# Attention on eight cores: the scores of a diagonal unit ahead of the step's projection on TensorE

## The diff under test

Where the unit `s + 5` is a diagonal unit, TensorE does its scores ahead of the tasks of `plan.main[s]`, and not behind them. In all other steps, and on all other engines, the order stays.

```diff
@@ -406,6 +406,7 @@
         first = lambda u: units[u][2] == 2 * units[u][1] + 1
         last = lambda u: units[u][2] == 0
+        diagonal = lambda u: units[u][2] == 2 * units[u][1]
         masked = lambda u: units[u][2] >= 2 * units[u][1]
@@ -706,8 +707,10 @@
                     i.then_inc(s_av, 1)
-                part(plan.main[s])
                 u = s + 5
+                scores_first = u < n and diagonal(u)
+                if not scores_first:
+                    part(plan.main[s])
                 if 0 <= u < n:
@@ -737,6 +740,8 @@
                     out_b(ps[:, jo, :], 3, jo, range(7))
+                if scores_first:
+                    part(plan.main[s])
```

## What the kernel has to compute

```python
def stick_breaking_attention(q, k, v):
    ...
        z = jnp.einsum('bhqd,bhkd->bhqk', qb, kb) * inv_sqrt_d
        qpos = q0 + jnp.arange(Q_BLOCK)[:, None]
        kpos = jnp.arange(kend)[None, :]
        mask = kpos < qpos
        log_beta = jax.nn.log_sigmoid(z)
        log_1m_beta = jnp.where(mask, log_beta - z, 0.0)
        suffix = lax.cumsum(log_1m_beta, axis=3, reverse=True) - log_1m_beta
        a = jnp.where(mask, jnp.exp(log_beta + suffix), 0.0)
        outs.append(jnp.einsum('bhqk,bhkd->bhqd', a.astype(vb.dtype), vb))
    ...

def stick_breaking_layer(x, c, k, v, mod_w, mod_b, norm_g, w_qz, w_out):
    ...
    q, z = jnp.split(proj, 2, axis=-1)
    o = stick_breaking_attention(split_heads(q), k, v)
    ...
    o = o * jax.nn.silu(z)
    return x + gate[:, None, :] * (o @ w_out)
```

## Where the time went without the edit

| | before |
|---|---|
| time, median of 3 runs | 1137.02 us (1134.56 to 1239.96) |
| profiled execution: its span, slowest core | 1136.3 us |
| TensorE matmuls busy | 968.2 us (85%) |
| VectorE busy | 903.7 us (80%) |
| ScalarE busy | 780.4 us (69%) |

### Profiler output for the unedited kernel

One profiled execution on the slowest core, in us unless ns is written; L12 is line 12 of the kernel. 1 busy time (PEld: TensorE's weight loads), 2 busy tenths in 40 slices (PEclk: granted clock), 3 DMA queues, 4 the chain that ended last, 5 costly groups with the idle time before them and its releaser, 6 DMA issues.

```text
span 1136.3 us, 19272 instructions; the slowest of 8 cores (1126.1 to 1136.3 us)
## 1 busy us (share of the span) xinstructions
PE 968.2 (85%) x6112; PEld 408.5 (36%) x6112; DVE 903.7 (80%) x1531; ACT 780.4 (69%) x935; POOL 99.9 (9%) x111
## 2 busy tenths in 40 slices
PE   0379979899899877888998988989989999888886
PEld 0035434334344444323333433433334334332222
DVE  0553778788556555999999999999999999978886
ACT  0225414326545326899999999998999998976783
POOL 0023201111165000000000000000000000000000
PEclk9989989989999989999999999999999999999998
DMA  8979973565040012020001020020020020102013
GB/s 207 223 180 173 233 229 121 160 193 158 0 75 1 1 19 38 1 38 1 2 3 36 2 35 4 1 38 1 2 38 1 1 39 1 20 1 75 35 40 148
DMA packets 27490, 73.13 MB, mean 64 GB/s; under 512 B 2176, under 2 KB 2176, under 8 KB 27392
## 3 DMA queue, kind: packets, MB, share of 16 engines
q1 hardware_dynamic: 19904, 48.83, 13.6%
q0 software_dynamic: 7488, 23.07, 11.7%
HBM read 84.47 MB, written 8.39 MB: 82 GB/s over the span
## 4 chain that ended last, share of the span: by engine, by line
PE 48%; ACT 17%; DVE 13%; issue 13%; DMA 8%; DVEq 0%; ACTq 0%; SPq 0%
PE ps L655 11%; PE ps L617 8%; DMA xT_sb<-modT 5%; ACT scratch_sb L877 5%; PE ps L562 4%; PE ps L692 4%; PE ps L568 4%; PE ps L626 4%; ACT scratch_sb L867 4%; PE ps L723 3%; ACT scratch_sb L862 3%; DMA xn_sb<-modT 3%; PE ps L706 3%; PE ps L729 2%; PE ps L684 2%
## 5 line engine op out<-in xcount | busy, mean ns | idle before, releaser
L877 ACT ACTIVATE scratch_sb<-ps 128x2048 bf16<-128x2048 f32 (+1 forms) x160 | 274.1, 1713 | 52.1 <-PE ps L729 27.8
L617 PE MATMUL ps<-xn_sb,wch_sb 128*128 128x512 bf16 x768 | 185.1, 385 | 20.9 <-DVE scratch_sb L980 6.4
L1105 DVE TENSOR_TENSOR scratch_sb<-scratch_sb 128x2048 bf16<-128x2048 bf16 (+1 forms) x160 | 178.0, 1113 | 4.0 <-ACT scratch_sb L862 3.7
L655 PE MATMUL ps<-xn_sb,scratch_sb 128*128 128x512 bf16 x768 | 176.4, 380 | 0.0
L867 ACT ACTIVATE scratch_sb<-scratch_sb 128x1024 bf16<-128x1024 bf16 (+1 forms) x160 | 157.6, 985 | 0.0
L862 ACT ACTIVATE scratch_sb<-ps 128x1024 bf16<-128x1024 f32 (+1 forms) x160 | 151.2, 945 | 9.0 <-PE ps L692 9.0
L1089 DVE TENSOR_SCALAR scratch_sb<-scratch_sb 128x2048 bf16<-128x2048 bf16 (+1 forms) x160 | 101.7, 635 | 34.4 <-ACT scratch_sb L877 34.3
L617 PEld LDWEIGHTS ps<-xn_sb,wch_sb 128*128 128x128 bf16 x768 | 69.2, 98 | 123.7 <-issue 55.3
L692 PE MATMUL ps<-scratch_sb,cst_sb 128*128 128x512 bf16 (+1 forms) x320 | 89.5, 361 | 24.4 <-ACT scratch_sb L867 23.6
L655 PEld LDWEIGHTS ps<-xn_sb,scratch_sb 128*128 128x128 bf16 x768 | 74.8, 98 | 89.2 <-issue 1.8
L723 PE MATMUL ps<-scratch_sb 64*128 64x512 bf16 (+1 forms) x640 | 90.7, 361 | 15.1 <-ACT scratch_sb L877 15.1
(11 more groups left out here) (92 smaller groups left out, 1166.8 us busy)
## 6 DMA issues: line engine op xcount, KB each, us to landing
xn_sb<-modT SPq DMA_DIRECT2D x40, 512.0 KB, 4.3
xT_sb<-modT SPq DMA_DIRECT2D x24, 512.0 KB, 14.0
wch_sb<-wB POOLq DMA_DIRECT2D x16, 512.0 KB, 6.5
xT_sb<-xT SPq DMA_DIRECT2D x3, 2048.0 KB, 28.0
scratch_sb<-wA POOLq DMA_DIRECT2D x12, 512.0 KB, 13.7
outT<-xT_sb SPq DMA_DIRECT2D x3, 2048.0 KB, 7.2
wch_sb<-wA POOLq DMA_DIRECT2D x4, 512.0 KB, 11.8
xT_sb<-xT POOLq DMA_DIRECT2D x4, 512.0 KB, 5.7
```

Of the source, the lines that this page charges most:

```text
L617: m = e.matmul(bank(t), lhsT=wch[:, buf, kc, g * 128:(g + 1) * 128], rhs=xn[:, t.tt, kc, :], start=(kc == 0), stop=(kc == 7))
L655: i = e.matmul(ps[:, (4 * k + gi) % 6, :], lhsT=WCH(j)[:, kc, g * 128:(g + 1) * 128], rhs=xn[:, tt, kc, :], start=(kc == 0), stop=(kc == 7))
L877: e.activation(out=Xb[:, u % NX, :, :, c0:TT].rearrange("p a b c -> p (a b) c"), in_=ps[:, 0:4, c0:TT], func=AF.Exp, scale=0.125).then_inc ...
L1105: e.tensor_tensor(out=Xs, in0=Xs, in1=Pb[:, s % 2, None, :, c0s:TT].to_broadcast([128, 2, 2, TT - c0s]), op=ALU.mult).then_inc(s_A, 1)
```

## Timing with the edit

Run time stayed within half a per cent, up by 0.23%.

The kernel after takes 1139.49 us (median of 15 runs, 1136.69 to 1196.40) against 1137.02 us before (15 runs, 1133.91 to 1239.96). The ratio is 1.0023, with a 95% interval of 1.0013 to 1.0033: about 2.5 us slower, small but clear of the scatter. Executions in which a whole die runs at a lower clock, such as the two upper ends, are left out of the ratios.

What follows compares the result with a forecast made beforehand. VectorE, busy 95.06 of 100 us, was taken to set the attention's pace if ScalarE feeds it in time; ScalarE's gain and VectorE's loss nearly cancel, leaving some 2 of 28 us: 1137 - 2 = 1135 us, range 1124 to 1148.

Steps and rivals of the forecast that it cites:

- an exchange: Diagonal units with a projection: ScalarE regains at most 27.8 us of idle time; VectorE idles about 1.1 us at the later projection.
- The sum: Over the attention's diagonals, ScalarE's gain and VectorE's loss nearly cancel: of 28 us some 2 us stay, 1137 - 2 = 1135 us.
- The rival of the prediction: VectorE never catches up: some 24 diagonals at 0.5 to 0.6 us add 14 us, giving 1151 us; no separate chance given.
- One price for all kinds: Diagonals with a z or v projection or the fold's preparation: one z example, VectorE left some 0.5 us behind, stood for all.

## Looking back

### Why the prediction was wrong

I forecast 1135 us, 2 us faster, in a range of 1124 to 1148 us. The time of 1139.5 us is in the range and on the wrong side.

**What held.** I expected an exchange: with its scores early, ScalarE no longer idles before the exp of a diagonal unit, and VectorE idles instead for the later projection. It was read correctly: the diagonal's exp starts without idle time, and VectorE waits 1.03 us where I had 1.1. The sum, some 2 us left of 28, is near what the least disturbed cores show: 556.4 us and not 558.1 for units 0 to 140, and 103.0 and not 103.4 for the 19 behind them. That the size fits is in good part luck. Nothing in my working gave 2 us and not 0 or 4, and the 2.1 us are made of unlike parts: the first 40 units lost 0.5 us, the four periods of 20 units behind them gained 0.3 us each, and units 120 to 140 gained 0.9.

**The step that failed.** The sum stopped at that schedule ("of 28 us some 2 us stay, so 1137 - 2 = 1135 us"). It put the effect of the new order on TensorE's clock at nothing, without a reason. The main cause of the measured loss is that with the whole change more cores run the last part of the attention longer at 1.2 GHz. With both kernels on one chip the mean granted clock was 0.9662 after and 0.9712 before, and the ratio 1.0031. Within one execution of the changed kernel, a core with about 7 us at 1.2 GHz three times over (round 1030, 1060 and 1100 us) took 106.0 + 42.1 = 148.1 us from unit 140 to its end; a core with about 3.4 us each time took 103.1 + 40.1 = 143.2 us. The first pattern was in 9 of 16 profiled cores of the changed kernel; before, 2 of 16 had two of the three stretches long and took 145.8 us, and the rest took some 143.7 (143.6 to 144.4).

The time is that of the slowest core. Against a usual core of before, such a core loses 148.1 - 143.7 = 4.4 us. Six of the nine have gained 1.7 us up to unit 140, which leaves 2.7 us; the other three were also at 1.2 GHz for 6.8 us in one period of the middle, and are 2 us late there too. The two comparisons gave 2.5 us (medians) and a ratio of 1.0031, 3.5 us. An estimate from the 32 profiled cores of the two kernels agrees. With the starts of the attention and the durations behind them drawn at random for eight cores, many times over, the slowest core takes 1136.9 us in the median with the durations of before and 1138.9 with those of the change. With the seven shorter ends of the change alone it takes 1135.8. Over all counted runs the fastest twentieth of the cores is quicker than before (under 1124.7 us against 1126.2) and the slowest twentieth slower (over 1138.9 against 1136.7): the schedule improved and the spread grew.

The Trainium skill ("TensorE: Matmul & The Clock Gate", "Part 1: The HAM clock gate") says that the gate which follows TensorE's activity grants one of two levels. The traces agree: windows of 1 us show 1.00 or 0.50, with other values only where the level changes. The Trainium skill says in the same place that the watch over this activity runs freely and does not begin anew with the kernel. The traces fit this as far as they go: cores with the same instructions got stretches of different length, but no run here shows what decided between them.

**The rival of the prediction.** I had the loss come, if at all, from VectorE never catching up, 14 us. It does not: with VectorE emptying the projection's bank behind its multiply and not ahead of it, a period of 20 units fell only from 79.7 to 79.5 us. That kernel had the new order too, and yet took 0.9977 of the time before (interval 0.9963 to 0.9991). None of its 8 profiled cores had the three long stretches.

**One price for all kinds.** I took z, v and the preparation to cost alike, from one z diagonal, and VectorE to set the pace everywhere, from its busy share of 95%. With one kind moved in a period of 80.0 us, z gained 1.0 us, v lost 0.3 and the preparation lost 0.4. The z sits where ScalarE had idled 1.47 us. At the v TensorE was itself the pace, with its matmuls back to back, and scores that wait 0.35 us for the bank stop it, so what ScalarE gained in one unit it lost in the next.

**What stays open.** With the scores ahead only at the first 18 of the 24 places that have a task (ratio 0.9994, clock 0.9706) or only at the last 6 (0.9993, clock 0.9701) the clock stayed as it was. It was lower where all 24 were moved: 0.9669 and 0.9662 with the change, 0.9681 with VectorE also emptying later. Why that combination lengthens the stretches was not found. There is one clue: eight of the nine cores with the long ends had also been at 1.2 GHz for 3.4 us in units 100 to 120, and none of the other seven, nor any of 16 before. That the low clock costs the time is shown by cores with the same instructions, at full clock and at 1.2 GHz. That the clock is lower with the new order is shown by the runs of both on one chip (24 of 80 cores under 0.9625 against 4 of 104) and by the first 14 counted runs of the change (35 of 112). A run with the same order and TensorE kept busy in its gaps, which would tell how the one brings about the other, was not made.

### What to carry to other kernels

An early start for one engine is worth what the pace-setter of the same stretch gets of it. Read each kind of place by itself; a kernel with repeated periods can test several variants in one run, one per period. Where the time is that of the slowest of several cores, compare the cores' spread and granted clock as well as one trace: here the least disturbed cores got 2 us quicker, and the kernel 2.5 us slower.

### What the runs showed of the hardware

TensorE's clock fell in parts where it was idle in many small pieces: it was busy for 5.55 of 10 us in the window before 1060 us, and near 598 us the clock fell on a core whose longest idle time in the 6 us before was 0.9 us. Whether a core stays at 1.2 GHz for about 3.4 or 6.8 us, or does not go there at all, differs between cores of one execution. In a period of 20 units 3.4 us at 1.2 GHz cost 0.8 to 1.3 us and 6.8 us cost 2.9. Three long instead of short stretches near the end cost 4.9 us. With a change of order that moves the work by 1 to 2 us, the cores that got the long ones went from none of 16 (2 with two of the three) to 9 of 16.
